# First network's up tile: two feature halves with joined 512-column matmuls, and another order of the loop

### What does this kernel compute?

```python
u = jax.nn.relu(rms_norm(h, mlp_norm_g) @ w_up)     # (256, 2048) @ (2048, 8192)
h = h + (u * u) @ w_down                            # (256, 8192) @ (8192, 2048)
```

### What was edited?

An up tile is made in two halves of 256 output features. A u token now has 512 input features by 256 output features, its weight chunk is loaded so (rows of 256 columns, `up_half_columns`), and the two matmuls that have the high weights as stationary operand are joined into one of 512 columns, whose moving operand is x's high and low part behind one another (`x2both`). A block of 128 output features so fills a bank: columns 0 to 255 hold high by high and low by high, columns 256 to 511 high by low. ACT copies the second part of both banks to SBUF (`up_copy`), DVE adds the first (`up_add`) into `mg_cols`, once for each half; the ReLU then reads `mg_cols` (in the first trip, whose group comes from the old form, PSUM as before). Both halves use banks 0 and 1, so the second half's first matmul waits for the first half's add, and the next trip's first half for the second's. The order of tokens, loads, sums and adds is new.

```diff
-MLP_LOOP = "dfdfdfdfufufufuuuuu"
+MLP_LOOP = "dfdffuufuufdfdfuuuu"
-MSUM_AT = {2: ("t1", "t2"), 6: ("t3",), 10: ("t4",)}
+MSUM_AT = {1: ("t1", "t2"), 7: ("t3",), 11: ("t4",)}
+MCHUNKS = (('d', 0), ('u', 0), ('u', 1), ('d', 1), ('u', 2), ('u', 3))
+UP_COPY, UP_ADD, UP_SQUARE, MU_SUMS = (14, 4), (15, 5), 6, 8
...
-        x2hi = sb("x2hi", [P, KB, S], F32R, at=proj_at + 24576)
-        x2lo = sb("x2lo", [P, KB, S], F32R, at=proj_at + 40960)
+        x2both = sb("x2both", [P, 2, KB, S], F32R, at=proj_at + 24576)
+        x2hi, x2lo = x2both[:, 0], x2both[:, 1]
...
+            def up_half_columns(x, g, i=None):
+                c = g * NT + (x // 2) * S
+                cols = slice(c, c + S) if i is None else bass.ds(i * NT + c, S)
+                return a["w_up"][(x % 2) * 1024:(x % 2 + 1) * 1024, cols].rearrange("(k p) n -> p k n", p=P)
...
-            def up_squared(g, q, i=None, per=0):
+            def up_squared(g, q=None, i=None):
                 more = 0 if i is None else i
-                act.wait_ge(pe_half, q + more * per)
+                if q is None:
+                    act.wait_ge(up_added, UP0 + 2 * (g - 2) + more * 2)
+                else:
+                    act.wait_ge(pe_half, q)
                 act.wait_ge(u_lo, g + more)
-                nc.scalar.activation(mg_cols[:].rearrange("p m (s n) -> p m s n", s=2), feature_cols2(), ACT.Relu).then_inc(relu_done, 1)
+                to = mg_cols[:].rearrange("p m (s n) -> p m s n", s=2)
+                nc.scalar.activation(to, feature_cols2() if q is not None else to, ACT.Relu).then_inc(relu_done, 1)
...
+            def up_copy(q, count, i=None):
+                more = 0 if i is None else i
+                act.wait_ge(pe_half, q + more * MN)
+                if i is not None or count > 1:
+                    act.wait_ge(up_added, UP0 + count - 1 + more * 2)
+                copy(up_low[:].rearrange("p m (s n) -> p m s n", s=2), up_parts(1)).then_inc(up_copied, 1)
...
                 for n in range(MN - 1):
-                    if n == 5:
-                        up_squared(2, q_mloop, i, MN)
-                    if n == MAT["f", 6] + 4:
+                    if n == UP_COPY[1] and i is not None:
+                        up_copy(q_mloop, 0, i)
+                    if n == UP_SQUARE:
+                        if i is None:
+                            up_squared(2, q_mloop)
+                        else:
+                            up_squared(2, i=i)
+                    if n == UP_COPY[0]:
+                        up_copy(q_mloop + m_count(MAT["u", 3]), 1, i)
+                    if n == min(MAT["f", 6] + 4, MN - 2):
                         up_hi(2, muhi, q_mloop + m_count(MAT["f", 6]), i)
                         mu_sums_hi(2, i)
                     mlp_hi(n, i)
...
+            def up_add(half_, count, i=None):
+                more = 0 if i is None else i
+                dve.wait_ge(up_copied, UP0 + count + more * 2)
+                if half_ == 0:
+                    dve.wait_ge(u_row_done, 3 + more)
+                to = mg_cols[:, 2 * half_:2 * half_ + 2].rearrange("p m (s n) -> p m s n", s=2)
+                V.tensor_tensor(to, up_parts(0), up_low[:].rearrange("p m (s n) -> p m s n", s=2), ALU.add).then_inc(up_added, 1)
...
                 for n in range(MN - 1):
-                    if n == 8:
+                    if n in adds:
+                        product_add(adds[n], i)
+                    if n == UP_ADD[1] and i is not None:
+                        up_add(1, 0, i)
+                    if n == MU_SUMS:
                         mu_sums(2, i)
-                    if n == MAT["f", 6] + 5:
+                    if n == UP_ADD[0]:
+                        up_add(0, 1, i)
+                    if n == min(MAT["f", 6] + 5, MN - 2):
                         up_lo(2, muhi, mulo, i)
                         mu_sums_lo(2, i)
-                    if n in adds:
-                        product_add(adds[n], i)
                     for form in MSUM_AT.get(n, ()):
                         mlp_sum(form, i)
                     mlp_lo(n, i)
...
+            def features_half(ready, w, x, step):
+                pe.wait_ge(*ready)
+                w0, w1_ = (quads_of(v) for v in w)
+                for j in range(4):
+                    kb = 4 * (x % 4) + j
+                    m0 = walked(x2hi[:, kb])
+                    both = x2both[:, :, kb].rearrange("p h (s n) -> p h n s", s=2)
+                    for m in range(2):
+                        c = slice(m * P, (m + 1) * P)
+                        mm(bank(m), w0[:, j, c], both, start=x % 4 == 0 and j == 0, stop=False, skip_group_check=True)
+                        ins = mm(bank(m)[:, 0:S], w1_[:, j, c], m0, start=False, stop=x % 4 == 3 and j == 3, skip_group_check=True)
+                ins.then_inc(pe_half, step)
...
                     if x == 0:
-                        pe.wait_ge(u_row_done, 3 + more)
-                    cols_half(ready, m_ring(n), (2 * x, 2 * x + 1), x == 0, x == 7, step=m_step(n))
+                        if i is None:
+                            pe.wait_ge(u_row_done, 3)
+                        else:
+                            pe.wait_ge(up_added, UP0 + i * 2)
+                    if x == 4:
+                        pe.wait_ge(up_added, UP0 + 1 + more * 2)
+                    features_half(ready, m_ring(n), x, m_step(n))
```

More of the change, by code:

```diff
@@ L297, in hybrid_blocks_kernel @@
         m_slo = sb("m_slo", [P, 4, 2, P], F32R, at=spots["xlo"] + 12288)
+        up_low = sb("up_low", [P, 2, S], at=proj_at + 16384)
         raw_x = sb("raw_x", [P, CK, NT], at=spots["mix"] + 8192)
@@ L381, in hybrid_blocks_kernel @@
         x_loaded, X0 = ld["second"], 16
+        up_copied, up_added, UP0 = ld["first"], ld["block"], 16
         T0 = 4 * MLP_TRIPS
@@ L490, in m_chunk @@
             k, x = MTOKENS[n]
-            return x // 2 if k == "d" else 2 + x // 2
+            return MCHUNKS.index((k, x // 2))
         def m_last(m):
-            return m_count(MAT[("d", 2 * m + 1) if m < 2 else ("u", 2 * m - 3)])
+            k, x = MCHUNKS[m]
+            return m_count(MAT[k, 2 * x + 1])
         def m_slot(m):
@@ L518, in m_bank, with up_parts @@
             return 5 if x % 2 else 4
+        def up_parts(low):
+            return ps_a[:, 0:2 * NT].rearrange("p (m c) -> p m c", c=NT)[:, :, low * S:(low + 1) * S].rearrange(
+                "p m (n s) -> p m s n", s=2)
         def m_turned(i, j):
@@ L615, in mlp_loads @@
                         sp.wait_ge(lo_done, q_mloop - 2 + 2 * m)
-                    sp.dma_start(m_slot(m)[:], down_rows(2 + m, 1, i) if m < 2 else up_columns(m - 2, 3, i)
-                                 ).then_inc(*((x_loaded, 16) if m % 3 == 2 else (w_loaded[2 + m % 3], 16)))
+                    k, x = MCHUNKS[m]
+                    to, src = m_slot(m)[:], None
+                    if k == "d":
+                        src = down_rows(2 + x, 1, i)
+                    else:
+                        to, src = to.rearrange("p k (j n) -> p (k j) n", n=S), up_half_columns(x, 3, i)
+                    sp.dma_start(to, src).then_inc(*((x_loaded, 16) if m % 3 == 2 else (w_loaded[2 + m % 3], 16)))
             ng = D_FF // NT
@@ L1400, in _ @@
                 if k == 2:
-                    up_squared(ng - 1, q_mend)
+                    up_copy(q_mend, 2 * MLP_TRIPS)
+                if k == 4:
+                    up_squared(ng - 1)
                 if k == 7:
@@ L2499, in _ @@
                     down_add(h, t, q_mend + 2 * n + 2, n0=D_LOOP + n, banks=(2, 6) if n < 2 else (4, 0), scale=s_rsq)
+                if k == 3:
+                    up_add(1, 2 * MLP_TRIPS)
                 if k == 7:
```

### What does the profiler show before the change?

The page is one execution under the profiler, slowest core; times in us unless marked ns, Lnnn a source line. Parts: engine busy times, 40 slices in busy tenths (PEclk is TensorE's granted clock), DMA queues, the critical chain, the costliest instruction groups (busy, mean ns, idle before and its releaser), DMA issues.

```text
span 2432.3 us, 36920 instructions
## 1 busy us (share of the span) xinstructions
PE 2422.0 (100%) x14027; PEld 2181.7 (90%) x14027; DVE 1838.7 (76%) x2359; ACT 1370.5 (56%) x1842; POOL 67.0 (3%) x57
## 2 busy tenths in 40 slices
PE   9999999999999999999999999999999999999998
PEld 8888888999999999998888889888889999999997
DVE  7676575578888888876555777666888888888877
ACT  7675554655555565655444555566765555555554
POOL 1022120000000000000000000000000000000000
PEclk9999999999999999999999999999999999999999
DMA  9755656566565656566654437675465555555554
GB/s 328 236 173 156 208 190 205 176 192 228 186 225 189 224 186 228 180 218 225 217 173 145 158 109 239 214 264 203 142 224 198 205 206 203 208 205 200 207 213 156
DMA packets 244980, 488.91 MB, mean 201 GB/s; under 512 B 8016, under 2 KB 17776, under 8 KB 244112
## 3 DMA queue, kind: packets, MB, share of 16 engines
q1 hardware_dynamic: 240704, 470.09, 57.8%
q0 software_dynamic: 3312, 13.92, 1.6%
q10 hardware_dynamic: 864, 3.55, 0.4%
HBM read 485.43 MB, written 2.10 MB: 200 GB/s over the span
## 4 chain that ended last, share of the span: by engine, by line
PE 98%; DMA 1%; DVE 1%; ACT 0%; SPq 0%; issue 0%; DVEq 0%
PE ps_a L3122 14%; PE ps_a L3124 14%; PE ps_a L3123 14%; PE ps_b L3860 6%; PE ps_b L3862 6%; PE ps_b L3861 6%; PE ps_a L3137 4%; PE ps_a L3138 4%; PE ps_a L3136 4%; PE ps_a L3881 2%; PE ps_a L3882 2%; PE ps_a L3880 2%; PE ps_b L3484 2%; PE ps_b L3486 2%; PE ps_b L3485 2%; PE ps_b L3459 1%
## 5 line engine op out<-in xcount | busy, mean ns | idle before, releaser
L865 ACT CAST whi<-raw 128x1024 fp32r<-128x1024 f32 (+3 forms) x753 | 769.7, 1031 | 675.4 <-PE ps_a L3124 376.7
L1891 DVE TENSOR_TENSOR wlo<-raw,whi 128x1024 fp32r<-128x1024 f32 (+2 forms) x441 | 529.3, 1208 | 327.6 <-ACT whi L865 325.6
L3122 PE MATMUL ps_a<-whi,xhi 128*128 128x512 f32 (+2 forms) x1292 | 483.2, 374 | 0.0
L3123 PE MATMUL ps_a<-wlo,xhi 128*128 128x512 f32 (+2 forms) x1292 | 477.0, 369 | 0.0
L3124 PE MATMUL ps_a<-whi,xlo 128*128 128x512 f32 (+2 forms) x1292 | 477.0, 369 | 0.0
L3122 PEld LDWEIGHTS ps_a<-whi,xhi 128*128 128x128 f32 x1292 | 244.2, 189 | 34.1 <-issue 3.8
L3124 PEld LDWEIGHTS ps_a<-whi,xlo 128*128 128x128 f32 x1292 | 244.2, 189 | 31.2
L3123 PEld LDWEIGHTS ps_a<-wlo,xhi 128*128 128x128 f32 x1292 | 244.3, 189 | 29.7
L3137 PE MATMUL ps_a<-x2lo,whi 128*128 128x256 f32 x856 | 235.4, 275 | 0.0
L3138 PE MATMUL ps_a<-x2hi,wlo 128*128 128x256 f32 x856 | 235.4, 275 | 0.0
L3136 PE MATMUL ps_a<-x2hi,whi 128*128 128x256 f32 x856 | 235.4, 275 | 0.0
(11 more groups left out here) (566 smaller groups left out, 4814.6 us busy)
## 6 DMA issues: line engine op xcount, KB each, us to landing
raw<-in_w_down SPq DMA_DIRECT2D x108, 1024.0 KB, 5.2
raw<-in_w_in SPq DMA_DIRECT2D x100, 1024.0 KB, 5.4
raw<-in_w_up SPq DMA_DIRECT2D x82, 1024.0 KB, 5.2
raw_x<-in_w_up SPq DMA_DIRECT2D x26, 1024.0 KB, 5.2
raw<-in_w_gate SPq DMA_DIRECT2D x26, 1024.0 KB, 6.7
raw_g<-in_w_gate SPq DMA_DIRECT2D x18, 1024.0 KB, 8.5
raw<-in_w_out SPq DMA_DIRECT2D x16, 1024.0 KB, 5.1
raw<-in_w_mix_out SPq DMA_DIRECT2D x16, 1024.0 KB, 5.1
```

The source lines that it names most:

```text
L865: return nc.scalar.copy(o, i)
L1891: return V.tensor_tensor(wlo[:, q % 4, :, 0:cols], raw[:, c % SLOTS, 2 * j:2 * j + 2, 0:cols], whi[:, q % 4, :, 0:cols].bitcast(F32), ALU. ...
L3122: mm(o, x0, m0, start=first and j == 0, stop=False)
L3123: mm(o, x0, m1, start=False, stop=False)
```

### How fast was the old version?

| | us |
|---|---|
| median of 3 runs (lowest, highest) | 2433.62 (2433.17, 2435.35) |
| the profiled execution | 2434.09 |
| its span, first to last instruction | 2432.3 |

### What was expected?

PE's matmuls bound the kernel, but new waits were to make trips 41.15 us: trip 0 gains 0.47, trips 1 to 12 lose 3.4, so 2434.09 + 2.9 = 2437.0, median 2436.5; range 2430 to 2442.

### Did it help?

About level: a run takes 0.26% more time than it did.

| | us |
|---|---|
| changed kernel, median of 11 runs (lowest, highest) | 2440.25 (2438.86, 2442.8) |
| kernel before, 11 runs beside them | 2434.07 (2433.17, 2435.35) |
| ratio, 95% interval | 1.0026 (1.0017 to 1.0034) |
| the changed kernel's profiled execution, its span | 2442.8, 2441.0 |

The change costs 6.2 us, or 0.26%, a little more than the 0.2% that the prediction took for the border of "the same". The forecast was 2436.5. The time lies in its whole range (2430 to 2442), but just above the forecast case's own (2434 to 2440) and on the slower side of the border at 2438.5, to which the prediction gave 28% against 59% for "the same"; it is near the rival in which the ring through the load decides (2440.7).

What follows compares the result with a forecast made beforehand.

Steps and rivals of the forecast that it cites:

- the same: Verdict for a measured time between 2428.8 and 2438.5 us, about 0.2% from no change; chance 59%.
- forecast case: Token 8 waits in trips 1 to 12, 41.15 us a trip; own range 2434 to 2440 us; chance 61%.
- the ring through the load: From DVE's add f0 through lo 14, the product-tile load and token 0's cast back to add f0: 41.2 us a trip.
- The joined matmul: In u tokens, one 512-column matmul replaces two of 256, saving 0.0075 us a pair, 0.47 us a trip.
- Where the gain goes: PE idles ahead of token 8 for DVE's lo, 0.6 to 0.8 us, in trips 1 to 12, not trip 0.
- First ring: From f0's end through adds, ReLU, square, hi 6 to lo 8: 12.39 us against PE's 11.72; trip 41.07 us.
- Second ring: Add f0 to lo 14, product-tile load, token 0's cast, back to add f0: 41.2 us, whatever PE does.
- So I take 10.5: Third load of the burst, needed by token 0, priced to land 10.5 us after the first issue.
- I take 41.15: Trip length taken between the two chains' 41.07 and 41.2 us, 0.28 over the kernel before.
- rival 2: Load's chain decides, slower: third load lands 10.8 us after first issue, 41.5 a trip, 2440.7 us; chance 19%.
- Rival 1: The cover holds: no token waits, trips of 40.40 us, 2427.5 us in all; chance 13%.
- Rival 3: Joining doesn't shorten: u tokens stay 2.68 us, token 8 waits 0.54, trip 41.41, 2440.1 us; chance 7%.

Runs made afterwards that it cites:

- run 512: Not a follow-up run: the words belong to "PE had run 512-column matmuls", meaning PE executed matmuls of 512 columns; no kernel or time goes with them.

### Why was the prediction right, and where it was short?

- **The joined matmul.** Right: u tokens of 2.62, trips of 40.38 without a wait, 0.49 us saved a trip where 0.47 was worked out (its own 64 x 0.0075 is 0.48). That is 7.6 ns a pair. By the rule of the Trainium skill (TensorE: Matmul & The Clock Gate, section "Wait — 56ns, not 53.3ns?"), one fixed cost of about 2.5 ns for any length, it would have been 2.6, an estimate; the measurement decides.
- **Where the gain goes.** Right in place, cause and trips: ahead of token 8, released by DVE, in trips 1 to 12, not in trip 0, behind a DVE gap of 2.1 us that ACT ends. The idle time on record is 0.46 to 0.74 us where 0.6 to 0.8 was forecast (1.63 in trip 2, which has 0.08 ahead of token 7 besides), the wait by starts 0.62 to 0.90. Nothing waits at tokens 0, 5 or 15.
- **First ring.** Right: 41.07 was summed, 41.11 measured with the load out of the way. The wait itself was 0.62, 0.05 under the sum; the term that was missing is PE's 0.10 after a wait.
- **Second ring.** The mechanism was right, and two steps were short. "So I take 10.5": the third load landed 10.55 to 10.71 us after the first issue in all the loop's bursts but one, 10.62 in the mean of those for trips 3 to 12, although no load stood before it; in the kernel before, with one still under way, it was 10.40 to 10.74. The cast started 0.10 after the landing, for which the sum had nothing, and DVE's two stretches were 0.14 shorter than summed (10.76 and 10.48 for 10.84 and 10.54). "I take 41.15": the sum itself was 41.22, and of two rings the longer sets the trip, not a value between them. So the trip is 41.31 and not 41.15: 10 x 0.16 = 1.6 us.
- **One late load.** In the burst issued at 588.09 the third landed 12.1 us after the first issue. The next trip took 42.82, 1.5 us over the others. No bound of the sum held such a load, since the trace of before has none in the loop. The kernel with the later ReLU has the same late burst (588.31 + 10.9 less 587.13 is 12.1) and trips of 40.38: its slack hides it. The last section tells what such loads have in common.

The last two make 3.1 of the 3.3 us by which the loop's loss exceeds the 2.9 of the forecast (6.2 in the profiled executions: 523.17 to 1054.41 before, 522.08 to 1059.49 after). They carry the result from "within 0.2%" to the mechanism of rival 2, which had named the landing as the deciding number. Its border of 10.65 was wrong: with 30.69 us for the rest, the load's ring is the longer one from 41.11 - 30.69 = 10.42 on, and the landings of this kernel lie on both sides of 10.65. That the time came within 0.5 us of rival 2's 2440.7 is luck: the rival had twelve trips of 41.5, the run ten of 41.31 in the mean and one late load.

- **Rival 1** (the cover holds) fell by 0.9 us a trip in this kernel, and is what one place in ACT's queue makes of it (2427.36 where it had 2427.5). **Rival 3** (joining doesn't shorten) fell at 0.216 us a joined matmul. The loads in rows of 1 KB landed in time, as priced.

### What carries over to other kernels?

Where one engine is busy all the time and a change saves it work, list for every other engine in the loop how early it is before its due, and follow a new wait through the queue of the engine that waits: the cost was not the two adds (1.4 us of DVE) but that a cast stood behind the ReLU that waited for them. A chain that comes back to itself a trip later through a load bounds the trip whatever the busiest engine saves, and its price needs the landings as they scatter, rare late ones included, because it passes on each lateness in full. To see whether such a chain sets the trip, take the landing off each trip: here the rest was the same to 0.03 us. Before giving up a saving that a wait eats, move the waiting instruction by one place.

### What did the runs show of the hardware?

- After a wait PE's first matmul held the next back by 0.10 us (0.32 between starts for 0.216), in each trip that waited.
- Late loads. In the loops of the ten profiled executions 111 of 120 bursts had the third load landed 10.38 to 10.78 us after the first issue, and nine 11.86 to 12.12. The nine are one or two in each of the seven kernels with joined matmuls; the other three have none. In all nine a packet of 16 KB of the queue that the page calls `q8 instruction` starts while the burst is under way, 1.2 to 9.6 us after its first issue. Among the 111 one burst has such a packet, 0.05 us after its first issue. A packet of `q14 instruction` alone (8 KB) goes with no delay in the two bursts that have one. The queues in the late burst of the changed kernel (588.09 to 600.21), and in the one at the same place in the unjoined kernel with the later ReLU, which landed after 10.69 us (587.98 to 598.67):

```profile
q8 instruction: 1, 0.02, 0.6%
q14 instruction: 1, 0.01, 0.2%
```
```profile
q14 instruction: 1, 0.01, 0.2%
```

So every late load goes with a packet of that queue. That the packet causes the delay was not tried, and why it falls into a burst in these kernels stays open.

- In the profiled execution of the changed kernel the granted clock fell to 0.5, the 1.2 GHz level, for 6.8 us in a later stage (from 1235.55). PE had run 512-column matmuls back to back and then, from 1232.57, 32 matmuls of 32 columns; behind them the fourteen distances between starts of 512-column matmuls from 1236.53 to 1242.52 make 6.0 us, where 0.216 each would make 3.0. So the drop cost that execution some 3 us, an estimate from these starts. The stretch about it:

```profile
1228.00:1242.00 14.00, 14.00 (x67) 12.32 (x67) 6.29 (x8) 2.78 (x3) 0.00 (x0) 0.77 0.47 150
```

The kernel before had 1.00 throughout that stage in its profiled execution. Of the ten profiled executions five show the drop there, for 3.4 or 6.8 us, and five don't, among them those of both kernels with the later load. So the change does not always bring it; what decides it stays open.
